# One order for the first two down slabs of FFN 1, and paired transposes in FFN 2, in an eight-core encoder trunk

## The chip, the cores and the metric

The kernel runs on all 8 cores of one Trainium2 chip (cores 0 to 3 are one die, 4 to 7 the other). The metric is device time in microseconds (us) of the slowest core. Every core computes 64 of the 512 output frames and recomputes the frames that these depend on, so that no data passes between cores. The median of three runs before the change is 630.99 us (630.48 to 632.43).

## The reference, cut to what matters

The model has two layers of width 1024. Layer 0 is a Mamba-2 mixer and a ConvFFN, layer 1 is a sliding-window attention and a ConvFFN. The change touches the two ConvFFNs only:

```python
def conv_ffn(h, up, conv_w, conv_b, down):
    u = causal_dwconv(h @ up, conv_w, conv_b)      # 1024 -> 5632, then a 3-tap convolution in time
    gate, val = jnp.split(u, 2, axis=-1)
    return (jax.nn.silu(gate) * val) @ down        # 2816 -> 1024
...
    h = h + rmsnorm(ffn, f_norm_post[i])
```

All is float32.

## The kernel before, in words

**Weights.** All weights are cut into 216 slabs of 128x1024 floats (512 KB). SyncE issues their loads in order (L193) into a ring of 22 places; each load waits until the slab that held its place is used up (for FFN 2's up slabs: until the up rounds that read them have counted `up_steps`, L188).

**FFN 1 (first ConvFFN, 194 columns, some 310 to 472 us).** TensorE computes 22 rounds of two up slabs each, one round `p` into banks `2*(p%3)` and `2*(p%3)+1` of PSUM. Most slabs are split into a high and a low part: ScalarE writes the high part (`fwhi`, L269), VectorE the low one (`fwlo`, L275), both into rings of four, and TensorE multiplies in two passes (L320 and L321). VectorE reads each round out of PSUM into `u` (L1480, L1481) and counts `u_done`; taps (L1511), SiLU and product follow, and the product is split too (`fh`). Then come the 22 down slabs. A down slab adds one part to each of the eight banks (`row_part`), so a bank can be written only once the up round that lies in it has been read. The last three up rounds (19, 20, 21) lie in banks 2 and 3, 4 and 5, 0 and 1. Down slab D0 therefore goes through the banks in the order 6, 7, 2, 3, 4, 5, 0, 1 and waits for `u_done` 20 before bank 2, 21 before bank 4 and 22 before bank 0; after it, D1 goes through banks 0 to 7, then D2 and so on. A use of a down slab is counted in `slab_used` after its last part; the high part of down slab `kk` waits for the use of slab `kk-4`.

**FFN 2 (second ConvFFN, 64 output frames, 539 to 624 us).** Its up part runs in nine rounds (0 to 8). A round multiplies four blocks at once in four 32-column groups of the array (L724) and leaves its sums in PSUM bank `r%2`. Around every round there is a chain over three engines:

- ScalarE copies the bank to `uc[r%2]` (`up_copy`, L1140; `up_copied`). The copy of round `r` also waits until `uc[r%2]` is free, that is for turn `r-2`.
- TensorE transposes `uc[r%2]` in four transposes (`up_turn`, L735) into bank `2+r%2`. This is called a turn.
- VectorE scales the result into `u1g` (`up_scaled`, L1654; `u1_done`).
- Then the 11 tiles `ct` are convolved: ScalarE's first tap (4 ACTIVATEs, L1156), VectorE's two other taps (8 instructions, L1675), ScalarE's SiLU (L1160), VectorE's product (`f1_prod_done`, L1646). Tile `ct` needs the rounds up to `last_round(ct)`, which is 0, 1, 2, 2, 3, 4, 5, 5, 6, 7, 8.

TensorE's order is written out by hand: round 0, round 1, turn 0, round 2, turn 1, ..., round 8, turn 7, then the down pairs (L748) 0 and 1, turn 8, eight transposes of the residual (L764), and the down pairs 2 to 10. Round `r` waits for copy `r-2`, turn `r` for copy `r`.

ScalarE's order is also fixed: it handles the tiles one after the other, and before tile `ct` it makes all copies up to number `last_round(ct)+1`. So the copies 2, 3, 4, 5, 6, 7 and 8 stand before the tiles 1, 2, 4, 5, 6, 8 and 9; there is none before the tiles 3 and 7. Every engine runs its queue in order:

```python
    for ct in range(CT1):
        q = ct % 2
        while copied < min(last_round(ct) + 2, ROUNDS):
            up_copy(copied)
            copied += 1
        act.wait_ge(k.u1_done, last_round(ct) + 1)
```

The functions that the diff touches, and what calls them:

Of the kernel before, what the change touches and what calls it, by code (L numbers as in the profile page):

```python
# [15 lines left out]
KT = DM // P  # L16
# [4 lines left out]
FT = DFF // P  # L21
# [24 lines left out]
D0 = U0 + 2 * FT  # L46
# [8 lines left out]
TG, GW, GO = 3, 24, 22  # L55
ROUNDS = TG * CT1 // 4 + 1
NW = 2 * GO + GW
SUM_STEP = 8
FIRST_BANKS = (2, 0, 1, 7, 4, 5)

# [117 lines left out]
def sp_program(k, sp):  # L178
# [38 lines left out]
    sp.dma_start(k.amask[:, :], k.d_amask).then_inc(k.late_loaded, 16)  # L217
    sp.dma_start(k.colmask[:, :], k.d_colmask.to_broadcast([P, NW])).then_inc(k.late_loaded, 16)
    for n in range(U0, N_SLABS):
# [13 lines left out]
def pool_program(k, pool):  # L233
# [21 lines left out]
    for i, n in enumerate((4, 2, 1)):  # L255
        pool.wait_ge(k.h1sq_done, 2)
        if i:
            pool.wait_ge(k.h1sq_added, i)
        pool.tensor_tensor(k.sqs[:, 0:n, 0:NW], k.sqs[:, 0:n, 0:NW], k.sqs[:, n:2 * n, 0:NW], ALU.add).then_inc(k.h1sq_added, 1)

# [26 lines left out]
def pe_program(k, pe):  # L287
# [19 lines left out]
    def slab_ready(n):  # L307
        if split_order(n) is not None:
            pe.wait_ge(*k.lo_ready(n))
        elif n in HALVED:  # L310
            pe.wait_ge(k.lo_dve, 3 * NG + HALVED.index(n) + 1)
        else:
            place, _, held = PLACES[n]
            pe.wait_ge(k.raw_loaded[place], 16 * held)

    def both(n, c, bank, halves, start, stop):

        i, w = HALVED.index(n) % FRING, slice(c * P, (c + 1) * P)
        width = halves.shape[2]
        pe.matmul(ps[:, bank, 0:2 * width], k.fwhi[i][:, w], halves, start=start, stop=False, skip_group_check=True)  # L320
        return pe.matmul(ps[:, bank, 0:width], k.fwlo[i][:, w], halves[:, 0, :], start=False, stop=stop, skip_group_check=True)  # L321

    def weights(n, c, w=P):
        return k.raw[PLACES[n][0]][:, c * w:(c + 1) * w]
# [128 lines left out]
    def with_first_slabs(step):  # L453
# [9 lines left out]
        if step == KT - 1:  # L463
            last.then_inc(k.dt_ready, 1)
        if step == SUM_STEP:
            pe.wait_ge(k.sq_added, KT)
# [13 lines left out]
    def rows_ready(n):  # L480
        slab_ready(n)
        if OUT0 + OUT_HALVED <= n < U0:
            pe.wait_ge(k.rows_lo, n - OUT0 - OUT_HALVED + 1)
        elif n < U0:
            pe.wait_ge(k.yn_done, n - OUT0 + 1)
        else:
            pe.wait_ge(k.rows_lo, DOWN_ROWS + n - D0 + 1)

    def row_part(n, m, stop):

        if n >= D0:
            return both(n, m, m, k.fh[(n - D0) % FRING][:, :, :], n == D0, stop)
        if n >= OUT0 + OUT_HALVED:
            return both(n, m, m, k.ynh[:, n - OUT0 - OUT_HALVED, :, :], n == OUT0, stop)
        return pe.matmul(ps[:, m, 0:NU], weights(n, m), k.yn[:, n - OUT0, :], start=(n == OUT0), stop=stop, skip_group_check=True)

    def slab_rows(n, order=range(KT), free={}):
        rows_ready(n)
        for m in order:
            if m in free:  # L500
                pe.wait_ge(k.u_done, free[m])
            last = row_part(n, m, False)
        last.then_inc(k.slab_used, 1)

    def tail_rows(n):

        for j in range(2):
            rows_ready(n + j)
        for m in range(KT):
            for j in range(2):  # L510
                last = row_part(n + j, m, j == 1)
                if m == KT - 1 and j == 0:
                    last.then_inc(k.slab_used, 1)
            last.then_inc(k.mix_ready if m < KT - 1 else k.slab_used, 1)
# [24 lines left out]
    for kk in range(EARLY, OUT_K - 2):  # L539
        slab_rows(OUT0 + kk)  # L540
# [30 lines left out]
        for v in range(2):  # L571
            slab(U0 + 2 * p + v, 2 * (p % 3) + v, up)
    last_up = [2 * (p % 3) + v for p in range(FT - 3, FT) for v in range(2)]
    for kk in range(FT - 2):
        if kk == 0:
            slab_rows(D0, (6, 7, *last_up), {last_up[2 * i]: FT - 2 + i for i in range(3)})
        else:
            slab_rows(D0 + kk)
    tail_rows(D0 + FT - 2)


# [129 lines left out]
    def up_round(r):  # L711

        if r >= 2:
            pe.wait_ge(k.up_copied, r - 1)
        blocks = round_blocks(r)
        for c in range(KT):
            if c % 2 == 0:
                for ct in sorted({ct for _, ct, _ in blocks}):
                    slab_ready(U1 + 4 * ct + c // 2)
            if r == 0 and c % 4 == 0:  # L720
                pe.wait_ge(k.hs1_done, c // 4 + 1)
            for j, (t, ct, cols) in enumerate(blocks):
                w = weights(U1 + 4 * ct + c // 2, c % 2, 512)[:, cols]
                last = pe.matmul(ps[32 * j:32 * j + 32, r % 2, 0:w.shape[1]], k.hs1[:, c, t, :], w,  # L724
                                 start=(c == 0), stop=(c == KT - 1))
                if c % 2:
                    last.then_inc(k.up_steps[j], 1)

    def up_turn(r):

        pe.wait_ge(k.up_copied, r + 1)
        if r >= 2:
            pe.wait_ge(k.u1_done, r - 1)
        for i in range(4 if r < ROUNDS - 1 else 1):
            last = pe.transpose(ps[:, 2 + r % 2, i * P:(i + 1) * P], k.uc[r % 2][:, i * P:(i + 1) * P], k.ident[:, :])  # L735
        last.then_inc(k.up_turned, 1)

    up_round(0)
    pe.wait_ge(k.h1sq_added, 3)
    pe.matmul(ps[:, 6, 0:NW], k.ones[:, :], k.sqs[:, 0, 0:NW], start=True, stop=True).then_inc(k.sq1_summed, 1)  # L740
    for r in range(1, ROUNDS):
        up_round(r)
        up_turn(r - 1)

    def down_pair(p, ct):

        for e in range(2):
            last = pe.matmul(ps[OUT * e:OUT * e + OUT, 4 + ct, :], k.f1[:, 2 * p + e, 0:OUT], weights(D1 + 2 * p + e, ct, 512),  # L748
                             start=(p == 0), stop=(p == FT // 2 - 1))
            if ct:  # L750
                last.then_inc(k.slab_used, 1)
        return last
# [6 lines left out]
    for p in range((FT - LATE) // 2):  # L759
        if p == 2:  # L760
            up_turn(ROUNDS - 1)
            pe.wait_ge(k.rcol_done, 2)
            for c in range(KT):
                last = pe.transpose(ps[0:OUT, 6 + c // 4, (c % 4) * P:(c % 4 + 1) * P], k.h1[:, c, 2:NQ], k.ident[:, :])  # L764
# [5 lines left out]
    for ct in range(2):  # L770
        for p in range((FT - LATE) // 2, FT // 2):
            if ct == 0:
                pair_ready(p)
            last = down_pair(p, ct)
# [6 lines left out]
def act_program(k, act):  # L781
# [12 lines left out]
    def rsqrt(out, src, scale=1.0 / DM):  # L794

        n = src.shape[0]
        own.link(act.activation(out, src, ACT.Ln, bias=k.eps[0:n, :], scale=scale))
        return act.activation(out, out, ACT.Exp, scale=-0.5)
# [331 lines left out]
    for half in range(2):  # L1130
        act.wait_ge(k.h1_done, half + 1)
        act.activation(k.sqs[:, 4 * half:4 * half + 4, 0:NW], k.h1[:, 4 * half:4 * half + 4, :], ACT.Square).then_inc(k.h1sq_done, 1)

# [9 lines left out]
    act.wait_ge(k.sq1_summed, 2)  # L1143
    rsqrt(k.rpre1[:, :], ps[:, 6, 0:NW]).then_inc(k.rcol_done, 1)
    copied = 1
# [38 lines left out]
def dve_program(k, dve):  # L1184
# [394 lines left out]
    def by_tile(name, off, half):  # L1579

        i = COL[name] + off + 4 * half
        return k.par[:, i:i + 4].rearrange("p (i o) -> p i o", o=1).to_broadcast([P, 4, NQ])
# [34 lines left out]
    for half, t in enumerate(halves):  # L1617
        dve.wait_ge(k.mixt_done, half + 1)
        own.done(dve.tensor_tensor(k.mixw[:, t, :], k.mixt[:, t, :], by_tile("b_post", 0, half), ALU.mult))
    own.done(dve.memset(k.h1[:, :, NQ:NW], 0.0))  # L1620
    dve.wait_ge(k.rcol_done, 1)
# [80 lines left out]
def trunk(nc, d_x, d_slabs, d_wdt, d_par, d_hpar, d_dskip, d_sinks, d_rows, d_dtmask, d_amask, d_colmask, d_out):  # L1702
# [5 lines left out]
    with ExitStack() as ctx:  # L1708
# [144 lines left out]
        @block.tensor  # L1853
        def _(pe):
            pe_program(k, pe)
# [85 lines left out]
```

## Time and profile before

| | us |
|---|---|
| median of 3 runs | 630.99 |
| time of the profiled execution | 632.73 |
| its span (slowest core, core 6) | 630.9 |
| spans of cores 0 to 7 | 627.0, 627.8, 626.5, 629.6, 626.7, 628.3, 630.9, 629.2 |
| TensorE busy on core 6 | 606.6 (96%) |
| VectorE, ScalarE busy | 418.0 (66%), 338.7 (54%) |
| mean granted TensorE clock, core by core | 0.988 to 0.996 |

TensorE is busy nearly all the time, so a change counts by what it does to TensorE's queue: idle time, slower clock, or work. In what follows "PE" is TensorE's matmuls, "ACT" ScalarE, "DVE" VectorE, "SPq" SyncE's queue of DMA issues; times are us from the span's start.

### The profile page before, as it was taken

To read this page: it belongs to the slowest core of one execution; us is meant where nothing else is said; L and a number is where in the kernel's file an instruction comes from. 1 tells how busy PE (TensorE), PEld (TensorE's weight loads), DVE (VectorE), ACT (ScalarE), POOL (GpSimd) and SP (SyncE) were. 2 spreads that over 40 slices of the span, in tenths; PEclk is the share of its full clock that TensorE was granted. 3 is DMA by queue.
4 is the path that set the end of the run, shared out by engine and by line. 5 is a ranking of instruction groups with operands and counts; after the bars stand their busy time and mean duration, and the time that the engine had idled before them with its cause. 6 is when DMAs were issued, how large, how long until landed. Compare 5 with 4: busy or idle time off the path is not lost.

```text
span 630.9 us, 10571 instructions; the slowest of 8 cores (626.5 to 630.9 us)
## 1 busy us (share of the span) xinstructions
PE 606.6 (96%) x3963; PEld 510.9 (81%) x3963; DVE 418.0 (66%) x882; ACT 338.7 (54%) x706; POOL 11.6 (2%) x26
## 2 busy tenths in 40 slices
PE   6999989999999999999999999989999999999995
PEld 5798879897979798989999999989999988333341
DVE  3787878686867777575568999897656462134452
ACT  4574783737474654545565765766547251133341
POOL 0000000000000000000010000000003000000000
PEclk8999899999999999999999999999999999999998
DMA  8835364444536261699758678687770945899992
GB/s 221 293 92 177 91 165 100 136 108 126 139 97 161 73 173 61 185 334 342 248 160 257 209 209 236 203 249 234 225 223 18 270 132 138 277 281 310 338 318 91
DMA packets 37804, 121.44 MB, mean 192 GB/s; under 512 B 4408, under 2 KB 8698, under 8 KB 37754
## 3 DMA queue, kind: packets, MB, share of 16 engines
q1 hardware_dynamic: 33482, 116.50, 60.3%
q10 hardware_dynamic: 4272, 4.28, 3.0%
q8 instruction: 32, 0.52, 0.4%
q14 instruction: 18, 0.15, 0.1%
HBM read 120.43 MB, written 0.33 MB: 191 GB/s over the span
## 4 chain that ended last, share of the span: by engine, by line
PE 68%; DVE 14%; ACT 7%; issue 5%; DMA 4%; SPq 0%; DVEq 0%; ACTq 0%
PE ps L305 10%; PE ps L320 10%; PE ps L724 9%; PE ps L299 5%; PE ps L297 5%; PE ps L298 5%; PE ps L321 4%; PE ps L563 3%; DMA more<-in_slabs 3%; DVE cv L1511 3%; DVE fwlo L275 3%; PE ps L663 2%; PE ps L591 2%; PE ps L584 2%; PE ps L408 2%
## 5 line engine op out<-in xcount | busy, mean ns | idle before, releaser
L297 PE MATMUL ps<-hs,whi 128*128 128x512 f32 x192 | 78.0, 406 | 0.0
L299 PE MATMUL ps<-hs,wlo 128*128 128x512 f32 x192 | 75.3, 392 | 0.0
L298 PE MATMUL ps<-hs,whi 128*128 128x512 f32 x192 | 75.2, 392 | 0.0
L320 PE MATMUL ps<-hs0h,fwhi 128*128 128x388 f32 x232 | 69.0, 366 | 0.6 <-DVE fwlo L275 0.6
L1239 DVE SCALAR_TENSOR_TENSOR cacc<-xbc,par,cacc 128x511 f32<-128x511 f32 (+3 forms) x96 | 63.8, 666 | 6.1 <-ACT cacc L859 3.8
L305 PE MATMUL ps<-hw,raw 128*128 128x194 f32 (+1 forms) x384 | 67.3, 331 | 0.0
L305 PEld LDWEIGHTS ps<-hw,raw 128*128 128x128 f32 x384 | 65.3, 192 | 0.6
L321 PE MATMUL ps<-hs0h,fwlo 128*128 128x194 f32 x232 | 58.6, 252 | 0.0
L275 DVE TENSOR_TENSOR fwlo<-more,fwhi 128x1024 fp32r<-128x1024 f32 x39 | 47.1, 1221 | 16.9 <-ACT fwhi L269 16.9
L320 PE MATMUL ps<-fh,fwhi 128*128 128x384 f32 x176 | 52.8, 372 | 2.0 <-DVE u L1481 2.0
L269 ACT ACTIVATE fwhi<-more 128x1024 fp32r<-128x1024 f32 x39 | 41.1, 1053 | 19.1 <-PE ps L321 19.1
L724 PE MATMUL ps<-more,hs 128*32 128x512 f32 (+1 forms) x384 | 47.9, 540 | 1.5 <-DVE hs L1636 1.5
L321 PE MATMUL ps<-fh,fwlo 128*128 128x192 f32 x176 | 44.9, 255 | 0.0
L320 PEld LDWEIGHTS ps<-hs0h,fwhi 128*128 128x128 f32 x232 | 43.6, 188 | 0.9 <-issue 0.9
L321 PEld LDWEIGHTS ps<-hs0h,fwlo 128*128 128x128 f32 x232 | 44.3, 191 | 0.0
L297 PEld LDWEIGHTS ps<-hs,whi 128*128 128x128 f32 x192 | 36.2, 189 | 8.2 <-issue 0.7
L299 PEld LDWEIGHTS ps<-hs,wlo 128*128 128x128 f32 x192 | 36.2, 188 | 7.9
L298 PEld LDWEIGHTS ps<-hs,whi 128*128 128x128 f32 x192 | 36.2, 189 | 7.4 <-issue 0.2
L282 DVE TENSOR_TENSOR wlo<-raw,whi 128x1024 fp32r<-128x1024 f32 x24 | 29.3, 1221 | 14.7 <-ACT whi L792 14.6
L859 ACT ACTIVATE cacc<-xbc,par 128x512 f32<-128x512 f32 (+1 forms) x32 | 23.9, 746 | 28.0 <-DVE xbc L1228 15.4
L275 DVE TENSOR_TENSOR fwlo<-raw,fwhi 128x1024 fp32r<-128x1024 f32 x24 | 29.0, 1222 | 13.0 <-ACT fwhi L269 13.0
L320 PEld LDWEIGHTS ps<-fh,fwhi 128*128 128x128 f32 x176 | 33.9, 193 | 2.3 <-DVE u L1481 2.3
(245 smaller groups left out, 1169.9 us busy)
## 6 DMA issues: line engine op xcount, KB each, us to landing
raw<-in_slabs SPq DMA_DIRECT2D x112, 512.0 KB, 6.8
more<-in_slabs SPq DMA_DIRECT2D x104, 512.0 KB, 7.3
csb<-cs_scratch ACTq DMA_DIRECT2D x8, 514.0 KB, 6.6
h<-in_x SPq DMA_DIRECT2D x8, 256.0 KB, 9.6
par<-in_par SPq DMA_DIRECT2D x1, 306.0 KB, 10.8
rows<-in_rows SPq DMA_DIRECT2D x1, 256.0 KB, 3.6
out<-down SPq DMA_DIRECT2D x2, 128.0 KB, 2.3
wdt<-in_wdt SPq DMA_DIRECT2D x1, 128.0 KB, 4.0
```

The source lines that it names most:

```text
L269: act.activation(k.fwhi[i % FRING][:, :], k.raw[place], ACT.Copy).then_inc(k.hi_act, 1)
L275: dve.tensor_tensor(k.fwlo[i % FRING][:, :], k.raw[PLACES[HALVED[i]][0]], k.fwhi[i % FRING][:, :], ALU.subtract).then_inc(k.lo_dve, 1)
L282: eng.tensor_tensor(k.wlo[i % HALVES][:, :], k.raw[PLACES[n][0]], k.whi[i % HALVES][:, :], ALU.subtract).then_inc(k.lo_ready(n)[0], 1)
L297: pe.matmul(ps[:, bank, :], wh, k.hs[:, c, 0, :], start=(c == 0), stop=False)
L298: pe.matmul(ps[:, bank, :], wh, k.hs[:, c, 1, :], start=False, stop=False)
L299: return pe.matmul(ps[:, bank, :], wl, k.hs[:, c, 0, :], start=False, stop=(c == KT - 1))
L305: return pe.matmul(ps[:, bank, 0:src.shape[1]], weights(n, c), src, start=(c == 0), stop=(c == KT - 1))
L320: pe.matmul(ps[:, bank, 0:2 * width], k.fwhi[i][:, w], halves, start=start, stop=False, skip_group_check=True)
L321: return pe.matmul(ps[:, bank, 0:width], k.fwlo[i][:, w], halves[:, 0, :], start=False, stop=stop, skip_group_check=True)
L724: last = pe.matmul(ps[32 * j:32 * j + 32, r % 2, 0:w.shape[1]], k.hs1[:, c, t, :], w, start=(c == 0), stop=(c == KT - 1))
L859: act.activation(dst, src, ACT.Identity, bias=col(k, "a_convb", tile), scale=col(k, "a_conv", 3 * 32 + tile)).then_inc(k.tap0_done, 1)
L1239: ins = dve.scalar_tensor_tensor(out=dst, in0=src, scalar=col(k, "a_conv", (3 - s) * 32 + tile), in1=dst, op0=ALU.mult, op1=ALU.add)
```

## The change

Two things change, both in TensorE's program alone; no instruction is added or taken out.

1. In FFN 1 the parts of D0 and D1 for banks 6, 7, 2, 3, 4, 5 come first (D0's six, then D1's six), then one wait for `u_done` 22, then banks 0 and 1 of D0 and of D1. Before, D0's two parts for banks 0 and 1 and so that wait stood ahead of all of D1.
2. In FFN 2 the turns 0 and 1 both follow round 2, turns 2 and 3 round 4, turns 4 and 5 round 6. Turns 6, 7 and 8 stay where they were.

```diff
+TURNS = {2: (0, 1), 4: (2, 3), 6: (4, 5), 7: (6,), 8: (7,)}
...
-    def slab_rows(n, order=range(KT), free={}):
+    def slab_rows(n):
         rows_ready(n)
-        for m in order:
-            if m in free:
-                pe.wait_ge(k.u_done, free[m])
+        for m in range(KT):
             last = row_part(n, m, False)
         last.then_inc(k.slab_used, 1)
...
-    for kk in range(FT - 2):
-        if kk == 0:
-            slab_rows(D0, (6, 7, *last_up), {last_up[2 * i]: FT - 2 + i for i in range(3)})
-        else:
-            slab_rows(D0 + kk)
+    for kk in range(2):
+        rows_ready(D0 + kk)
+        for m in (6, 7, *last_up[:4]):
+            if kk == 0 and m in (last_up[0], last_up[2]):
+                pe.wait_ge(k.u_done, FT - 2 + (m == last_up[2]))
+            row_part(D0 + kk, m, False)
+    pe.wait_ge(k.u_done, FT)
+    for kk in range(2):
+        for m in last_up[4:]:
+            last = row_part(D0 + kk, m, False)
+        last.then_inc(k.slab_used, 1)
+    for kk in range(2, FT - 2):
+        slab_rows(D0 + kk)
     tail_rows(D0 + FT - 2)
...
     for r in range(1, ROUNDS):
         up_round(r)
-        up_turn(r - 1)
+        if r in TURNS:
+            for before in TURNS[r]:
+                up_turn(before)
```

## Rows read from the trace of the kernel before

**Rows 1.** Who waited for whom, core 6, whole span, TensorE (total, times, longest).

```profile
PE ps L320 <- DVE u L1481: 2.0, 1, 2.0
...
PE ps L724 <- DVE hs L1636: 1.5, 1, 1.5
...
PE ps L748 <- DMA more<-in_slabs: 0.6, 1, 0.6
```

**Rows 2.** Instructions in order of time, TensorE, core 6, D0 to D3 (start, duration).

```profile
420.81 0.36 PE L320 MATMUL ps<-fh,fwhi 128*128 128x384 f32 x1
...
422.25 0.36 PE L320 MATMUL ps<-fh,fwhi 128*128 128x384 f32 x1
...
424.74 0.45 PE L320 MATMUL ps<-fh,fwhi 128*128 128x384 f32 x1 [2.04 <-DVE u L1481]
...
425.84 0.58 PE L320 MATMUL ps<-fh,fwhi 128*128 128x384 f32 x1
426.38 0.57 PE L320 MATMUL ps<-fh,fwhi 128*128 128x384 f32 x1
...
431.59 0.36 PE L320 MATMUL ps<-fh,fwhi 128*128 128x384 f32 x1
```

**Rows 3.** Instructions in order of time, VectorE, core 6, same stretch.

```profile
419.38 2.35 DVE L275 TENSOR_TENSOR fwlo<-more,fwhi 128x1024 fp32r<-128x1024 f32 x2
424.13 0.56 DVE L1481 TENSOR_TENSOR u<-u,rpre 128x388 f32<-128x388 f32 x1
424.88 1.22 DVE L275 TENSOR_TENSOR fwlo<-more,fwhi 128x1024 fp32r<-128x1024 f32 x1
427.87 1.22 DVE L275 TENSOR_TENSOR fwlo<-more,fwhi 128x1024 fp32r<-128x1024 f32 x1
431.02 0.35 DVE L1473 TENSOR_TENSOR fh<-f,fh 128x192 fp32r<-128x192 f32 x1
```

**Rows 4.** Busy time by windows, core 5 of all, TensorE: busy (count), granted clock, DMA share, GB/s.

```profile
420.00:430.00 10.00, 7.96 (x45) 0.83 0.81 279
534.00:544.00 10.00, 8.51 (x79) 1.00 0.86 271
```

**Rows 5.** Chain that ended last, core 6, FFN 2 and the tail (start, duration).

```profile
561.50 0.59 PE ps L735 x4
562.09 7.00 PE ps L724 x64
...
600.05 1.88 PE ps L724 x61
...
602.60 18.13 DMA more<-in_slabs
...
620.87 1.09 PE ps L748 x4
```

**Rows 6.** Instructions in order of time, TensorE, core 6, down pairs 0 and 1 and after.

```profile
602.45 3.65 PE L748 MATMUL ps<-more,f 128*64 128x512 f32 x16
...
606.03 0.33 PE L735 MATMUL ps<-ident,uc 128*128 128x128 f32 x1
606.20 1.04 PE L764 MATMUL ps<-ident,h 128*64 128x128 f32 x8
607.16 1.08 PE L748 MATMUL ps<-more,f 128*64 128x512 f32 x4
```

**Rows 7.** Instructions in order of time, ScalarE and VectorE, core 6, FFN 2.

```profile
562.13 0.56 DVE L1654 TENSOR_TENSOR u1g<-ps,rgroups 128x384 f32<-128x384 f32 x1 [3.58 <-PE ps L735]
562.72 1.44 ACT L1156 ACTIVATE cv<-u1g,par 128x66 f32<-128x66 f32 x4 [0.32 <-DVE u1g L1654]
...
573.91 1.43 ACT L1156 ACTIVATE cv<-u1g,par 128x66 f32<-128x66 f32 x4
577.27 0.31 ACT L1160 ACTIVATE cv<-cv 128x132 f32<-128x132 f32 x1 [1.93 <-DVE cv L1675]
577.49 0.58 ACT L1140 ACTIVATE uc<-ps 128x512 f32<-128x512 f32 x1
577.97 1.43 ACT L1156 ACTIVATE cv<-u1g,par 128x66 f32<-128x66 f32 x4
...
600.26 0.58 ACT L1140 ACTIVATE uc<-ps 128x512 f32<-128x512 f32 x1
```

## The prediction, made before the changed kernel was run

> **What bounds the kernel now.** I read the spans of the cores first, then the busy shares, then who waited for whom, and at the two changed places the instructions in order of time. TensorE is busy for 96% of the span, so idle time of the other engines counts only where TensorE ends up behind it. Over the whole span TensorE has one wait that part 1 addresses, 2.04 us for `u` of the last up round [rows 1, 2]. In FFN 2 it has no wait on ScalarE's copies at all: the chain is rounds of 7.00 us and turns of 0.59 us without a gap, and the reader is to see that until round 8 nothing but TensorE's own work stands in it [rows 5]. At the very end core 6 waits for the last slab [rows 1, 5].
>
> **Part 1, D0 and D1.** The six parts of D0 start at 420.81 to 422.25, one each 0.29 us [rows 2]. The next could start at 422.54; it starts at 424.74, when `u` (424.13 + 0.56 = 424.69) is there [rows 2, 3]. So 2.20 us are lost from start to start. And there is a second loss: from 425.84 on the parts come 0.54 us apart (426.38 less 425.84) where 0.29 is normal, the half clock. From 424.74 to D3's first part at 431.59 lie 2 + 8 + 8 = 18 parts, 18 x 0.29 = 5.2 us at full clock, and 6.85 us passed, so the low clock cost some 1.65 us. In the ten microseconds around it the granted clock averages 0.83, 1.7 us lost; the same view gives 0.83 on every one of the eight cores. After the 1.49 us idle before round 0 of FFN 2 it gives 1.00, on every core too [rows 1, 4]. A 2.04 us stall drops the clock to 1.2 GHz everywhere, one of 1.49 us doesn't.
>
> After the change, D1's six parts run from 422.54 to 424.28. D1's data are there: the two `fwlo` before (D0's and D1's) end at 421.73 [rows 3]. Of the stall, 424.74 - 424.28 = 0.46 us is left, which by the row of 1.49 us doesn't drop the clock. The four parts for banks 0 and 1 end at 424.74 + 4 x 0.29 = 425.9. What is late next is the weight: D2's `fwlo` ends at 424.88 + 1.22 = 426.10, so D2 runs from 426.15 to 428.5; D3's ends at 427.87 + 1.22 = 429.09, and D3 starts at 429.15. Neither hangs on TensorE's order: they follow VectorE's own work for the last up round. D4's `fh` ends at 431.37 [rows 3], D3 at 429.15 + 8 x 0.29 = 431.47, so nothing is late from there on; after D4 ScalarE and VectorE need some 1.4 us for a slab and TensorE 2.3. D3 started at 431.59 [rows 2] and now at 429.15: **2.44 us gained**. If the clock still falls, the 1.65 us fall partly into the waits for D2 and D3, which are 0.25 and 0.65 us, and I take the gain then as 1.9 (as low as 1.6 if nothing of it did). The two bounds are 1.6 and 2.5 (TensorE without the waits for D2 and D3 would be at 424.74 + 12 x 0.29 = 428.2, which the weights forbid). Slab use is counted for D0 0.6 us after the wait as before, for D1 earlier, so no load is held up. All that follows hangs on TensorE by semaphores and moves with it.
>
> **Part 2, what the pairs save.** Four transposes with the change of shape cost 0.59 us [rows 5]. Nine in a row take 607.16 - 606.03 = 1.13 us, 0.125 each [rows 6]. Two turns together then take 0.59 + 4 x 0.125 = 1.09 instead of 1.18: **0.09 us for each of three pairs, 0.27 in all** (bounds: 8 x 0.12 = 0.96 and 1.18 for a pair, so 0 to 0.66).
>
> **Part 2, what the pairs cost.** Turn 2 now comes a round later, and with it the scale, and tiles 2 and 3, which both need round 2; but ScalarE has copy 4 behind tile 3 in its queue, and round 6 waits for copy 4. It is the same for turn 4: tile 5, copy 6, tile 6, tile 7 and only then copy 7, for which turn 7 waits. The links of the chain, from start to start: turn to scale 0.63 (561.50 to 562.13), scale to first tap 0.59, first tap to SiLU 3.36, SiLU to the next tap or copy 0.22, copy to tap 0.48, copy to its end 0.58 [rows 5, 7]. In the times of the old trace, so without part 1:
>
> Round 2 starts at 553.91, with no turn ahead, and ends at 560.91; turns 0 and 1 to 562.00; round 3 to 569.00, round 4 to 576.00, turns 2 and 3 to 577.09, round 5 to 584.09. (Copy 3 is made at about 569.8, so turn 3 has it.) Turn 2 at 576.00 gives scale 576.63, tap of tile 2 577.22, SiLU 580.58, tap of tile 3 580.80, SiLU 584.16, copy 4 from 584.38 to 584.96. Round 6 could start at 584.09 and starts at about 585.02: **a stall of 0.93 us**, under the 1.49 that left the clock alone.
>
> Round 6 ends at 592.02, turns 4 and 5 at 593.11, round 7 at 600.11, turn 6 at 600.70, round 8 (1.88) at 602.58. Turn 4 at 592.02 gives scale 592.65, tap of tile 5 593.24, SiLU 596.60, copy 6 596.82, tap of tile 6 597.30, SiLU 600.66, tap of tile 7 600.88, SiLU 604.24, copy 7 from 604.46 to 605.04. Turn 7 waits until 605.08: **a stall of 2.50 us**. In the old trace copy 7 started at 600.26 [rows 7], 1.1 us ahead of need. Behind turn 7 in TensorE's queue stand all the down pairs. Sum: 0.93 + 2.50 - 0.27 = 3.16; turn 7 stood at 601.93 and stands at 605.08, **3.15 us later**. Turn 8 has its copy in time (tile 8 from 604.94, SiLU 608.3, copy 8 done at 608.8, turn 8 not before 605.08 + 0.59 + 3.58 = 609.25 [rows 6]), and the last product comes some 4.5 us later than its 611.9, at about 616.5, ahead of pair 10 at 623.
>
> **The clock after turn 7's wait.** 2.50 us idle is more than the 2.04 that dropped it on all eight cores, so I charge it again, in the dense matmuls of the down pairs, at the price of part 1: 1.7 us at most, 1.6 with a little of the low stretch in the stall itself. Bounds 0 and 1.7.
>
> The Trainium skill, "TensorE: Matmul & The Clock Gate", section "Why this matters for your kernels", tells to avoid idle gaps between bursts of matmuls, and puts the gap that harms longer than either of these two stalls; by it the sum below would be 1.6 us less. The trace doesn't agree, it shows the half clock after 2.04 us [rows 2, 4]; so it stands as a rival and not in the sum.
>
> **The sum.** On a core that doesn't wait for the last slab: -2.44 + 3.15 + 1.6 = +2.3 us. On core 6 the matmuls on that slab could have started at 607.16 + 15 x 0.86 = 620.03 (15 half pairs; two pairs take 3.58, a half about 0.86 without the ends) and came at 620.87 [rows 5, 6]; this wait of 0.84 goes, as the slab's load hangs on round 8, which ends 2.44 - 0.65 = 1.8 us earlier than before. So core 6 gains it: +1.5. In the profiled execution (time 632.73, span 630.9, 1.8 around it) that is 632.4 for core 6 and 629.6 + 2.3 = 631.9 for core 3, so +1.5 at the slowest. That execution lies 1.74 us above the median, and faster ones may have no wait for a slab, for which +2.3 holds. I take +2.0 on 630.99, **633.0 us**.
>
> **The rivals.** *The copies are never late* (the pairs only save): -2.44 - 0.27, with core 6's slab still in the way perhaps, 628.5. For it: no wait on a copy in the old trace. Against: ScalarE's order is fixed, and copy 7 stands behind three tiles of 3.6 us. It decides at copy 7: if that is done before round 8 ends, this is the case. It would have to run 2.5 us sooner than my chain. *The clock stays up at turn 7* (the page's rule): 633.0 - 1.6 = 631.4. *The slab wait decides in most runs*, as on core 6: 632.5. *Part 1 gains little*, since D2's and D3's weights are later still or the clock falls all the same, gain 0.5 to 1.0 instead of 2.4, while part 2 costs all of it: 634.7. *The change doesn't do what it says*: turns aren't adjacent in TensorE's queue. Excluded by the code.
>
> **How the numbers follow.** What this kernel's measurement can tell from no change is about 0.3%, 1.9 us: 629.1 to 632.9. The forecast has 0.47 (of it 0.41 slower by more than 0.3%, 0.06 within, as it lies near the border), part 1 small 0.12 (slower), slab wait 0.13 (within 0.10, slower 0.03), clock stays 0.14 (within), pairs only save 0.14 (faster). So slower 0.56, within 0.30, faster 0.14. The range takes in all but the ends: 629.4 to 634.9.
>
> **What would show it.** In the profile after: TensorE's 2.0 us wait for `u` becomes 0.3 to 0.5 and the clock in that window is 1.00; D3 starts 2.4 us sooner. A new wait L724 <- ACT `uc` of 0.9 us before round 6, and L735 <- ACT `uc` of about 2.4 before turn 7, then half clock for some 3.4 us in L748. No wait of L748 for a slab. I am wrong if copy 7 starts before round 8 ends, if the clock holds after turn 7, or if D3 starts later than 430 on core 6.

## The result, and the profile after

The changed kernel is slower: 634.23 us median of 5 runs (633.89 to 635.76) against 630.99; the ratio of the comparable runs is 1.0047, 95% interval [1.0025, 1.0068], which is 3.0 us more (1.6 to 4.3). Every ratio leaves out, for both kernels, the runs in which a slower state of the chip lengthened the cores of a die; "us more" and "us less" are worked out from the ratio and 630.99. The profiled execution took 634.11 us, its span is 631.8 (core 3), the spans of the eight cores lie between 628.1 and 631.8. In this profile L320 of before is L321, L724 (up rounds) is L731, L735 (turns) L742, L748 (down pairs) L757, L1140 (copies) L1149.

Who waited for whom, changed kernel, core 3, TensorE:

```profile
PE ps L742 <- ACT uc L1149: 2.6, 1, 2.6
...
PE ps L731 <- ACT uc L1149: 1.0, 1, 1.0
...
PE ps L321 <- DVE u L1490: 0.3, 1, 0.3
```

The wait for `u`, 2.04 us in [rows 2], is down to 0.3. Two waits on ScalarE's copies are new, both within 0.1 us of the forecast. Where D0 to D3 run, changed kernel, core 3, TensorE and then VectorE in order of time:

```profile
423.30 0.36 PE L321 MATMUL ps<-fh,fwhi 128*128 128x384 f32 x1
424.05 0.44 PE L321 MATMUL ps<-fh,fwhi 128*128 128x384 f32 x1 [0.30 <-DVE u L1490]
...
425.46 0.44 PE L321 MATMUL ps<-fh,fwhi 128*128 128x384 f32 x1
...
428.45 0.44 PE L321 MATMUL ps<-fh,fwhi 128*128 128x384 f32 x1 [0.47 <-DVE fwlo L276]
...
423.44 0.56 DVE L1490 TENSOR_TENSOR u<-u,rpre 128x388 f32<-128x388 f32 x1
...
424.19 1.22 DVE L276 TENSOR_TENSOR fwlo<-more,fwhi 128x1024 fp32r<-128x1024 f32 x1
...
427.17 1.22 DVE L276 TENSOR_TENSOR fwlo<-more,fwhi 128x1024 fp32r<-128x1024 f32 x1
```

D3 starts at 428.45, 4.45 us after `u` is ready (423.44 + 0.56 = 424.00). Before it was 431.59 less 424.69, 6.90 [rows 2, 3]. The gain at D3 is 2.45 us. D2 (425.46) and D3 both start as soon as their `fwlo` ends: VectorE's work sets the pace there.

The chain that ended last, changed kernel, core 3, FFN 2 and the down pairs:

```profile
543.89 13.87 PE ps L731 x128
557.76 1.02 PE ps L742 x8
558.78 13.87 PE ps L731 x128
572.66 0.60 PE ps L742 x4
573.28 0.57 DVE u1g L1663
...
581.06 0.59 ACT uc L1149
581.69 7.07 PE ps L731 x64
588.76 0.60 PE ps L742 x4
589.39 0.57 DVE u1g L1663
...
593.58 0.58 ACT uc L1149
...
601.22 0.59 ACT uc L1149
601.86 0.66 PE ps L742 x4
602.51 5.26 PE ps L757 x16
...
608.91 13.91 PE ps L757 x64
```

Before, this chain was TensorE alone up to the end of round 8 [rows 5]. Now it leaves TensorE after turn 2 (572.66) and comes back with copy 4 (581.06), leaves it after turn 4 (588.76) and comes back with copy 7 (601.22). The first two down pairs (16 records at 602.51) take 5.26 us instead of 3.6 [rows 6]: the half clock. Windows of the changed kernel, TensorE, cores 0 and 3 (busy, granted clock, DMA share, GB/s):

```profile
core 0: us, PE busy (x), PEclk, DMA share, GB/s
421.00:431.00 10.00, 9.21 (x62) 1.00 0.73 262
...
599.00:609.00 10.00, 7.41 (x65) 1.00 1.00 324
...
core 3: us, PE busy (x), PEclk, DMA share, GB/s
421.00:431.00 10.00, 9.20 (x61) 1.00 0.63 216
...
599.00:609.00 10.00, 7.40 (x43) 0.83 1.00 317
```

In the D0 stretch the clock is now 1.00 on every core where it was 0.83 [rows 4]. In the stretch of turn 7 it is 0.83 (1.7 us lost) on six cores and 1.00 on cores 0 and 5.

For the comparison of kernels, three stretches of every core, taken from the first and last starts of their lines (us, to 0.1, the value that most cores share; "up to" where cores differ):

| kernel | last unsplit up slab of FFN 1 to end of its down slabs | FFN 2: round 0 to first down pair | first to last start of the down pairs | ratio to before |
|---|---|---|---|---|
| before | 58.7 | 63.0 | 19.8, up to 20.2, 20.6 on core 6 | 1 |
| changed | 56.5 | 66.0, up to 66.4 | 21.0 to 21.5, 19.8 on cores 0 and 5 | 1.0047 |
| e1 part 1 only | 56.5 | 63.0 | 19.8, up to 20.1 | 0.9965 |
| e2 part 2 only | 58.7, 57.1 on core 1 | 66.0, up to 66.5 | 19.8 to 23.3 | 1.0075 |
| e3 copies 4, 7 early | 56.5 | 62.1 | 22.3, 24.0 on three cores | 1.0009 |
| e4 22 fillers | 56.5 | 68.3 | 19.8 | 1.0032 |
| e5 copies 4, 7, 8 early | 56.5 | 62.1 | 19.8 | 0.9946 |
| e6 11 fillers | 56.5 | 66.0 | 19.8 | 1.0010 |
| e7 filler before D0's wait | 57.1 | 63.0 | 19.8 | 0.9976 |
| e8 first pair only | 56.5 | 62.7 | 19.8 | 0.9950 |

The stretch between the first two columns is 63.8 us in all ten.

One thing in the first column isn't explained. On one to four cores of every kernel but e2 this stretch takes 0.8 us more than the table says: on core 6 before, on cores 1, 3 and 7 of the changed kernel. A down slab from D4 on takes 2.32 us there and 2.28 on the others, and the granted clock is 1.00 on both. Core 6 before and core 3 after, which the profiles show as the slowest, both have it, so it doesn't make part 1's gain.

### The profile page after: what moved, and what is told of

It is laid out like the page before. It is cut to its first block, busy times and chain, and to the rows that moved or that the text cites. A ratio compares the mean times of both kernels' runs of the same rounds, so it can differ in the third digit from the quotient of the medians.

```text
span 631.8 us, 10571 instructions; the slowest of 8 cores (628.1 to 631.8 us)
## 1 busy us (share of the span) xinstructions
PE 606.1 (96%) x3963; PEld 510.0 (81%) x3963; DVE 417.8 (66%) x882; ACT 338.1 (54%) x706; POOL 11.6 (2%) x26
## 4 chain that ended last, share of the span: by engine, by line
PE 68%; DVE 16%; ACT 9%; issue 6%; DMA 1%; DVEq 0%; ACTq 0%; SPq 0%
PE ps L306 9%; PE ps L321 9%; PE ps L731 7%; PE ps L299 5%; PE ps L298 5%; PE ps L300 5%; PE ps L322 4%; PE ps L757 3%; DVE cv L1520 3%; DVE fwlo L276 3%; PE ps L562 3%; PE ps L670 2%; PE ps L598 2%; PE ps L591 2%; PE ps L409 1%
## 5 line engine op out<-in xcount | busy, mean ns | idle before, releaser
L321 PE MATMUL ps<-hs0h,fwhi 128*128 128x388 f32 x232 | 69.0, 366 | 0.7 <-DVE fwlo L276 0.7
L1248 DVE SCALAR_TENSOR_TENSOR cacc<-xbc,par,cacc 128x511 f32<-128x511 f32 (+3 forms) x96 | 63.8, 667 | 6.1 <-ACT cacc L868 3.8
L321 PE MATMUL ps<-fh,fwhi 128*128 128x384 f32 x176 | 51.5, 365 | 0.8 <-DVE fwlo L276 0.5
L731 PE MATMUL ps<-more,hs 128*32 128x512 f32 (+1 forms) x384 | 47.7, 540 | 1.5 <-DVE hs L1645 1.5
L321 PEld LDWEIGHTS ps<-hs0h,fwhi 128*128 128x128 f32 x232 | 43.6, 188 | 0.9 <-issue 0.9
L731 PEld LDWEIGHTS ps<-more,hs 128*32 128x32 f32 x384 | 14.5, 110 | 25.8 <-issue 25.7
```

The source lines that it names most:

```text
L1248: ins = dve.scalar_tensor_tensor(out=dst, in0=src, scalar=col(k, "a_conv", (3 - s) * 32 + tile), in1=dst, op0=ALU.mult, op1=ALU.add)
```

## The experiments

**e1 and e2: each part alone.** e1 has part 1 and the old `up_turn(r - 1)` after every round; e2 has the old order of D0 and D1 and `TURNS`.

> Part 1 alone (the new order of D0 and D1; turns as before). Theory: 2.4 us less than before, 628.6 us, ratio 0.996; TensorE's wait for u of the last up round is 0.3 us, the granted clock there 1.00, D3 starts 2.4 us sooner, and no wait on a copy in FFN 2. Rival, the gain is given back later (the last slab's load, or the weights of D4 and on): under 1 us less than before, 630.0 to 631.0, with a new wait behind D3.

Measured: ratio 0.9965 [0.9953, 0.9978], 2.2 us less. The table gives the same: 2.2 us in FFN 1, nothing elsewhere, so nothing is given back. D3 starts 4.45 us after `u` on every core, as in the changed kernel.

> Part 2 alone (paired turns; D0 and D1 as before). Theory, two late copies and a fall of the clock: 3.15 us of net delay and 1.3 to 1.7 us of half clock, less up to 0.8 us where a core waited for its last slab anyway: 4.0 to 5.0 us more than before, 635.0 to 636.0; waits of 1.0 us before round 6 and 2.6 us before turn 7. Rival, the slab's landing hides most: 2 us more, 633. Should the parts not add up (this run's loss less part 1's gain not 3.2 us), one of them depends on the other.

Measured: 1.0075 [1.0055, 1.0095], 4.7 us more; waits of 1.0 and 2.6 us as in the changed kernel. The parts add up: -2.2 + 4.7 = +2.5 against +3.0 (1.6 to 4.3), within the intervals.

**e3: two copies ahead of their tiles.**

```diff
-        while copied < min(last_round(ct) + 2, ROUNDS):
+        while copied < min(last_round(ct) + 2 + (ct in (3, 7)), ROUNDS):
```

> The changed kernel with ScalarE's copy 4 ahead of tile 3 and copy 7 ahead of tile 7, nothing else. Theory (the loss is only the place of two copies in ScalarE's queue): both waits gone, no half clock, 2.7 us less than before, 628.3 us, ratio 0.9957; against part 1 alone 0.27 us less. Rival (paired turns cost by themselves, in the eight transposes, in VectorE's later start or in the loads): both waits on copies go, yet the time stays at 632 to 634 with the loss in another place, such as f1 products late for the down pairs.

Measured: 1.0009 [0.9991, 1.0027], 2.4 us better than the changed kernel, 3.3 us short of what I expected. In us it is 631.6 (630.4 to 632.7), between the theory's 628.3 and the rival's 632 to 634, whose lower end the interval reaches. The two waits are gone, up to the first down pair 3.9 us are won (66.0 to 62.1), but one wait has come up elsewhere. TensorE and then ScalarE of e3, core 4, in order of time:

```profile
600.09 3.65 PE L757 MATMUL ps<-more,f 128*64 128x512 f32 x16
606.16 0.33 PE L742 MATMUL ps<-ident,uc 128*128 128x128 f32 x1 [2.42 <-ACT uc L1149]
...
602.25 1.44 ACT L1165 ACTIVATE cv<-u1g,par 128x66 f32<-128x66 f32 x4 [0.16 <-DVE u1g L1663]
605.62 0.31 ACT L1169 ACTIVATE cv<-cv 128x132 f32<-128x132 f32 x1 [1.93 <-DVE cv L1684]
605.85 0.26 ACT L1149 ACTIVATE uc<-ps 128x128 f32<-128x128 f32 x1
```

Turn 8 stands after two down pairs and waits for copy 8, and copy 8 stands behind tile 8 (602.25 to 605.9). TensorE is there earlier than in the changed kernel, where the stall at turn 7 had given ScalarE the time. The theory "the place of two copies" fell. The rival was right that the loss would turn up in another place; whether its cause was right too, that the pairs cost by themselves, is what e5 decides.

**e5: copy 8 too.** The tuple of e3 is `(3, 7, 8)`.

> As e3, and copy 8 ahead of tile 8 too. Moving copies 4 and 7 only moved the wait: TensorE then waited 2.4 us at turn 8 for copy 8, which stood behind tile 8. Theory (three copies behind late tiles are the whole loss): no wait on a copy is left, from round 0 to the first down pair 62.1 us as in e3 (63.0 before), from the first to the last down pair 19.8 us, clock 1.00 in them; 3.1 us less than before, ratio 0.995. Rival (the tiles are now so late that something else turns up, the products for the down pairs or the last slab): the wait moves again, and the ratio is 0.998 or more.

Measured: ratio 0.9946 [0.9927, 0.9965]. No wait on a copy is left, and the chain is TensorE's again. Chain of e5, core 7, the slowest:

```profile
543.18 13.87 PE ps L731 x128
557.05 1.02 PE ps L742 x8
558.08 13.87 PE ps L731 x128
571.94 1.02 PE ps L742 x8
572.97 13.87 PE ps L731 x128
586.84 1.02 PE ps L742 x8
587.86 7.00 PE ps L731 x64
...
597.92 3.58 PE ps L757 x16
```

So the paired turns cost nothing by themselves and save 0.9 us. Part 2's loss was the place of two copies in ScalarE's queue, with the clock that fell after the second wait; the third copy became a wait only when the first two were moved. This version beats both kernels: 3.4 us less than before by its ratio (2.2 to 4.6), and the stretches give 2.2 + 0.9 = 3.1. That it is also faster than e1 (0.9965) the stretches alone show; the intervals of the two ratios overlap.

**e4 and e6: matmuls of ones in the stall before turn 7.**

```diff
             for before in TURNS[r]:
+                if before == ROUNDS - 2:
+                    keep_clock(22)        # e6: 11
                 up_turn(before)
```

> The changed kernel with 22 matmuls of ones into a free bank ahead of the wait for copy 7 (some 2.4 us of them, in the time of the wait). Theory (the idle time of 2.5 us drops the clock, and this costs up to 1.7 us beside the wait itself): turn 7 starts no sooner, the clock stays at 1.00 in the down pairs on all eight cores, the time is 1.3 to 1.7 us less than the changed kernel's 634.2, about 632.7. Rival (the low clock costs nothing, because the down pairs wait for something else): time unchanged at 634.

Measured: 1.0032 [1.0018, 1.0046], and the experiment was badly sized: one such matmul takes 0.22 us (it is 2 of the records that the profile counts), so the first down pair came at 68.3 and not 66.0 us after round 0. The clock is 1.00 on all cores, but the test was spoiled by my own delay.

> As e4 with 11 matmuls of ones instead of 22. One takes 0.22 us, so the 22 ran for 4.8 us and put turn 7 off by 2.3 us. 11 take 2.4 us, the length of the wait. Theory (the low clock costs 1.7 us where it comes, beside the wait): from round 0 to the first down pair 66.0 us as in the changed kernel, clock 1.00 on all eight cores and 19.8 us from the first to the last down pair on all (21.5 on those of the changed kernel that dropped); time 1 to 1.7 us less than the changed kernel's, ratio to before 1.002 to 1.003. Rival: ratio 1.0047 as the changed kernel.

Measured: 1.0010 [0.9998, 1.0023], with 66.0 us unchanged and 19.8 us on all eight cores. Windows of e6, core 0 (all eight cores give 1.00 here), and its TensorE in order of time:

```profile
599.00:609.00 10.00, 10.00 (x57) 1.00 0.98 301
...
597.07 2.72 PE L356 MATMUL ps<-ones 128*128 128x128 f32 x22
599.73 0.66 PE L742 MATMUL ps<-ident,uc 128*128 128x128 f32 x4
```

Turn 7 starts as late as in the changed kernel, only the clock is kept; against 1.0047 that is worth 2.3 us by the ratios, whose intervals just miss each other, and up to 1.7 us by the stretches.

**e7: matmuls of ones in D0's stall, in the kernel before.** They go to free columns of bank 7. This kernel's output is another (off by 0.08 of its size), so it serves for its times alone; its other work is the same.

```diff
             if m in free:
+                if free[m] == FT:
+                    keep_clock(9, 7, 384)
                 pe.wait_ge(k.u_done, free[m])
```

> The kernel before with 9 matmuls of ones (2.0 us) into free columns of bank 7 ahead of D0's wait for u of the last up round, so that TensorE isn't idle in it. It parts the two gains of part 1. Theory (2.2 us of wait and 1.65 us of half clock, of which part 1 takes 2.2 to 2.4 in all, because the weights of D2 and D3 then set the pace): the wait stays, the clock stays at 1.00, D3 starts 1.65 us sooner, ratio 0.9975. Rival (the low clock is hidden by late weights): D3 starts 0.5 us sooner at most, ratio 0.9995 or more.

Measured: 0.9976 [0.9967, 0.9986], the stretch 57.1 us instead of 58.7, the clock there 1.00 on all eight cores. e7, core 6, TensorE (the last line is D3's first part) and then VectorE in order of time:

```profile
421.04 2.19 PE L355 MATMUL ps<-ones 128*128 128x128 f32 x18
...
428.45 0.36 PE L320 MATMUL ps<-fh,fwhi 128*128 128x384 f32 x1
...
422.63 0.56 DVE L1483 TENSOR_TENSOR u<-u,rpre 128x388 f32<-128x388 f32 x1
```

D3 starts 428.45 - 423.19 = 5.26 us after `u`, where it was 6.90 before [rows 2, 3] and is 4.45 in the changed kernel. The clock alone is thus 1.6 us of part 1's 2.2. The new order adds 0.8 us at D3 and 0.6 over the whole stretch, although it takes 1.7 us out of the wait for `u` (2.04 to 0.30): the low parts of D2's and D3's weights hold TensorE up for the rest.

**e8: only turns 0 and 1 paired.** `TURNS = {2: (0, 1), 3: (2,), 4: (3,), 5: (4,), 6: (5,), 7: (6,), 8: (7,)}`.

> The changed kernel with the pair of turns 0 and 1 alone, turns 2 to 7 as before. Tiles 0 and 1 have one copy (copy 2) between them and it is due a round later. Theory (a pair saves 0.29 us, 0.16 in the transposes and 0.13 in two rounds without a turn between; it costs only where a copy stands behind two or more late tiles): no wait on a copy, from round 0 to the first down pair 62.7 us, ratio 0.996 (part 1's gain and 0.3 us). Rival (any late turn costs): a wait on a copy before round 4 and 63.0 or more.

Measured: 0.9950 [0.9932, 0.9967], 62.7 us, no wait on a copy. Here a late turn cost only where a copy that TensorE waits for stood behind two or more late tiles (copy 4 behind the tiles 2 and 3, copy 7 behind 5, 6 and 7); between the tiles 0 and 1 stands copy 2, and it is early enough.

## Why the prediction was right, and where it missed

**What bounds the kernel.** Right: what TensorE lost or gained in its three stretches came out of the time. The sum of their changes lies in the interval of the ratio for the changed kernel (a core whose clock fell), e1, e5, e6, e7 and e8; in e2 and e3, where the clock makes the cores differ (+3.0 to +6.5 and -0.6 to +1.1 us), the two overlap. Only e4 misses, +3.1 us by the stretches and +2.0 (1.1 to 2.9) by the ratio; why is open.

**Part 1.** D3 at 429.15 in the old trace's times was the forecast; measured 4.45 us after `u`, which is 424.69 + 4.45 = 429.14. The 0.46 us of the stall that were to be left are 423.30 + 0.29 to 424.05, 0.46, and they don't drop the clock. The stretch as a whole gained 2.2 and not 2.44: D3 takes 2.38 us up to D4's start and D4 2.33 up to D5's, where a down slab took 2.28 before. Of this 0.08 is the first part after the wait for D3's weight, 0.37 to the next instead of 0.29; the rest is open. The bounds of 1.6 to 2.5 hold it. Which part of the gain is the clock and which the wait, the forecast had right too (1.65 of clock, e7: 1.6).

**What the pairs save.** This step was mis-sized, and outside its bounds: 0.27 us forecast, 0 to 0.66 as bounds, 0.9 measured (63.0 to 62.1 in e5). Eight transposes take 1.02 us and not 1.09, and two rounds without a turn between them take 13.87 and not 14.00, a saving that I hadn't looked for: 0.16 + 0.13 = 0.29 for each pair. In the old trace something stands between every two rounds, so it couldn't be read there.

**What the pairs cost.** Right in mechanism and nearly in size. Forecast 0.93 us before round 6 and 2.50 before turn 7, measured 1.0 and 2.6. The sum, 3.15 us forecast, is 3.0 in e2 and the changed kernel (66.0 less 63.0), and two errors meet in it. The stalls are 3.6 us together and not 3.43. The pairs save 0.16 three times and 0.13 twice, 0.74 and not 0.27 (the rounds 5 and 6 of the third pair have a stall between them). And the first group after each of the two waits takes 0.07 us longer (7.07 and 0.66 in the chain above). So 3.6 - 0.74 + 0.14 = 3.0: of the 0.47 us that the pairs save beyond the forecast, 0.17 went into longer stalls and 0.14 into these two groups. That turn 8 would have its copy is right too, by the margin of 0.4 us that was forecast (on core 5, whose clock held, copy 8 ends at 604.73 and turn 8 starts at 605.2), but I took it for harmless; e3 showed that it is the next wait behind.

**The clock after turn 7.** Price right, 1.7 us (21.5 less 19.8), frequency not. I charged it to every core, since the 2.04 us stall had dropped all eight, and named a clock that holds as a sign of being wrong; on cores 0 and 5 it held. It fell to half on six of eight cores in the changed kernel, on two of eight in e2 (cores 4 and 5), and in e3, with a stall of 2.4 us before turn 8, on three of eight; after D0's stall it fell on seven of eight in e2. On core 5 of e2 it stayed at half for twice as long and cost 3.1 us (66.5 and 22.4 us instead of 66.0 and 19.8). That six of eight costs the kernel nearly as much as all, as the slowest core decides, is argued and not measured. So the rule behind this term, that a stall longer than 2.04 us always drops the clock, was wrong, and that most cores followed it in the profiled execution was in part luck.

The rival that the clock stays up fell: it went to half on six cores, and in e6, which kept it, the down pairs take 19.8 us on all eight cores instead of up to 21.5. The Trainium skill, "TensorE: Matmul & The Clock Gate", section "Why this matters for your kernels", warns of gaps longer than these, and by it the clock would have stayed up; the trace doesn't agree, its granted clock is 0.83 around the 2.6 us.

**The sum.** I took +2.0, between +1.5 for a core that had waited for its last slab and +2.3 for one that hadn't; measured +3.0 (1.6 to 4.3). The stretches give -2.2 + 3.0 + 1.7 = +2.5 for a core whose clock falls, where +2.3 was forecast: a gain 0.2 us too large, a cost 0.15 too large and a clock 0.1 too cheap, which partly cancel. The allowance for the slab looks mis-sized: core 6 did have 20.6 us in its down pairs before, where the others have 19.8 to 20.2, and no wait for a slab is left after, but that is one core's gain in one execution. The interval holds +2.0 and +2.5 alike, so the runs don't decide this. One small slip is in its working: 607.16 + 15 x 0.86 is 620.06 and not 620.03, so that wait was 0.81 and not 0.84 us.

**The rivals.** "The copies are never late" is refuted by the two waits, "part 1 gains little" by e1, "the slab wait decides" (+1.5) only narrowly, by an interval that starts at 1.6.

## What to carry to other kernels

Grouping work on one engine to save switches moves its results later, and what counts is not when their consumer needs them but what stands behind them in the queue of the engine in between: here three short copies that TensorE waits for stood behind tiles that had come late. Walk such a queue to its end and not to the first wait, since the removal of a wait brings the next one up (e3). A stall of some 2 us of TensorE can have a second price in the clock, here 1.6 to 1.7 us each time; filling the stall with useless matmuls shows it apart, and moving other work into it, as D1's parts here, takes away both.

## What the runs showed of the hardware that I had not expected

Two up rounds of four 32-column groups with nothing between them take 13.87 us, with a turn between them 7.00 each. So a turn between two rounds costs 0.13 us beyond its own 0.59 in the chain. And the four transposes of a second turn add 0.43 (1.02 less 0.59), so some 0.16 of the 0.59 is paid once for each group of transposes.

The same stall doesn't always drop the clock: 2.6 us of idle before turn 7 did it on six cores in one execution and on two in another, and the 2.04 us before D0's last parts on eight and on seven. The 1.49 us before round 0 did it on none, in all ten profiles. And in e2 there was a third value of the granted clock, on two cores of one die in the down pairs. Windows of e2, TensorE:

```profile
core 1: us, PE busy (x), PEclk, DMA share, GB/s
...
612.00:622.00 10.00, 10.00 (x40) 0.81 0.23 73
core 2: us, PE busy (x), PEclk, DMA share, GB/s
...
612.00:622.00 10.00, 10.00 (x50) 1.00 0.26 95
```

Cores 0 and 1 stayed at 0.81 to the end of the pairs (23.3 and 23.2 us instead of 19.8), cores 2 and 3 of the same die at 1.00. What set it off isn't known from these runs. The Trainium skill, "TensorE: Matmul & The Clock Gate", section "Part 1: The HAM clock gate (the "warmup" mystery)", tells of a peak-current limiter that takes a whole die to 13/16 of the clock; the value agrees with the 0.81 here, but only two of the die's four cores show it.
